# Loading and splitting the merge stage's weights during the windowed attention

### What does this kernel compute?

```python
oa = diff_attention(...)      # A: (1024, 512)
ob = latent_attention(...)    # B: (1024, 512)
oc = window_gqa(...)          # C: (1024, 512), banded windowed attention
g = jax.nn.sigmoid(gates.astype(jnp.float32)).reshape(b, s, N_BRANCH, d)
merged = g[:, :, 0] * (oa @ w_branch_a) + g[:, :, 1] * (ob @ w_branch_b) + g[:, :, 2] * (oc @ w_branch_c)
x = x + merged @ w_o          # w_branch_*: (512, 1024), w_o: (1024, 1024), all float32
h = rms_norm(x, norm_ffn_g)   # then router softmax, expert choice, experts
```

### What was edited?

The merge's 20 raw weight blocks get places of their own, the very places of their low parts, so that `w_lo` is later written over the raw block in place. They are loaded in C's tiles 1 to 6, three or four in each tile, each between two parts of the query load (SyncE's loop over the tiles is unrolled for this). Pool (GpSimd), idle in C, makes `w_hi` and `w_lo` of the first nine blocks during C. The other eleven are split by ACT and DVE in the merge as before, since their `w_hi` lie where C still has its buffers. The wait for C's last two output transfers moves from the end of the attention block to SyncE and ACT at the start of the merge block, and the small loads (`wr`, `gT`) go ahead of the border.

```diff
@@ attention, sync engine
+                sp.wait_ge(B["pv"], done(U_B * T))
-                merge_in.weights(sp)
-                with sp.Fori(1, T - 1) as t:
+                for t in range(1, T - 1):
+                    rows = merge_in.turns[t - 1]
                     q_bc(C, D["qc"], P, t + 1, 0)
+                    merge_in.rows(sp, rows[0:1])
                     q_bc(C, D["qc"], P, t + 1, 1)
+                    merge_in.rows(sp, rows[1:2])
                     send(C, 2 * OUT_W, t - 1, 0)
                     q_bc(C, D["qc"], P, t + 1, 2)
+                    merge_in.rows(sp, rows[2:3])
                     q_bc(C, D["qc"], P, t + 1, 3)
+                    merge_in.rows(sp, rows[3:])
                     send(C, 2 * OUT_W, t - 1, 1)
...
                 merge_in.first_tile(sp)
                 sp.wait_ge(A["sent"], landed(T))
-                for X in (B, C):
-                    for i in range(2):
-                        sp.wait_ge(X[f"sent{i}"], landed(T))
+                for i in range(2):
+                    sp.wait_ge(B[f"sent{i}"], landed(T))
@@ attention, gpsimd (at its end)
+                merge_in.split(pool)
@@ merge, places
-        late = zone(nc, 8, 104)
-        sb = zone(nc, 104, 180)
+        NEAR = 9
+        sb = zone(nc, 8, 136)
+        w_lo = [sb(f"mw_lo{i}", [P, DM], F32R) for i in range(NW)]
+        w_hi = [sb(f"mw_hi{i}", [P, DM], F32R) for i in range(NEAR)]
         o_in = sb("o_in", [P, NB * OUT_W])
         sig = [sb(f"msig{i}", [P, 512]) for i in range(3)]
+        sb = zone(nc, 136, 180)
+        w_hi += [sb(f"mw_hi{i}", [P, DM], F32R) for i in range(NEAR, NW)]
+        sb = zone(nc, 8, 88)
+        row_in = [sb(f"row_in{i}", [P, DM]) for i in range(NW)]
@@ merge, what the attention calls
+        turns = [range(0, 3), range(3, 6), range(6, 9), range(9, 12), range(12, 16), range(16, NW)]
...
+        def split_near(pool):
+            for i in range(NEAR):
+                row_landed(pool, i)
+                nc.gpsimd.tensor_copy(w_hi[i][:], row_in[i][:]).then_inc(S["near_hi"], 1)
+                pool.wait_ge(S["near_hi"], i + 1)
+                nc.gpsimd.tensor_tensor(w_lo[i][:], row_in[i][:], w_hi[i][:].bitcast(F32), ALU.subtract).then_inc(S["near_lo"], 1)
@@ load_first_tile: also the small loads
+            sp.dma_start(wr[:], w_router.rearrange("(k p) n -> p k n", p=P)).then_inc(S["small"], 16)
+            with nc.allow_non_contiguous_dma(reason="4 KB of gains, once"):
+                sp.dma_start(gT[:], g_ffn.rearrange("(k p) -> p k", p=P)).then_inc(S["small"], 16)
@@ merge, sync engine
-                for i in range(NBR, NW):
-                    if i >= NBR + 2:
-                        sp.wait_ge(S["w_lo"], i - 1)
-                    buffer, landed_in, _ = stage_of(i)
-                    sp.dma_start(buffer[:], w_rows(i)).then_inc(landed_in, 16)
@@ merge, tensor engine, branch(t, b, h)
-                        pe.wait_ge(S["w_lo"], OK * (b + 1))
+                        pe.wait_ge(S["near_lo"], min(NEAR, OK * (b + 1)))
+                        if b == 2:
+                            pe.wait_ge(S["w_lo"], NBR - NEAR)
@@ merge, scalar engine, first turn
+                for sent in c_sent:
+                    act.wait_ge(sent, landed(T))
...
-                        w_hi_of(0, OK)
                         hi_o(t, 0)
-                        w_hi_of(OK, 2 * OK)
                         hi_o(t, 1)
-                        w_hi_of(2 * OK, NBR + KT // 2)
+                        w_hi_of(NEAR, NBR + KT // 2)
@@ merge, vector engine, first turn
-                        w_lo_of(0, OK)
                         lo_o(t, 0)
-                        w_lo_of(OK, 2 * OK)
                         lo_o(t, 1)
-                        w_lo_of(2 * OK, NBR)
-                        dve.wait_ge(S["w_lo"], NBR)
+                        w_lo_of(NEAR, NBR)
```

More of the change, by code:

```diff
@@ L1762, in _, with __init__ @@
                 sweep(dve, [(0, sub_c), (8, o_c)], U_C, T, peel_last=True)
-        return [s for group in (L, A, B, C) for s in group.values()]
+        return C["sent0"], C["sent1"]
 class MergeIn:
-    def __init__(self, weights, first_tile):
-        self.weights, self.first_tile = weights, first_tile
+    def __init__(self, rows, turns, split, first_tile):
+        self.rows, self.turns, self.split, self.first_tile = rows, turns, split, first_tile
 def merge(nc, flags, ident, x, w_branch, w_o, g_ffn, w_router, x2_out, aff, D, attention_first):
@@ L1804, in merge, with row_landed @@
         neg_half = sb("mneg_half", [P, 1])
-        sb = zone(nc, 56, 104)
-        row_in = [sb(f"row_in{i}", [P, DM]) for i in range(NBR)]
         ssq, var, rs, top, neg, den, rden = (few[:, i:i + 1] for i in range(7))
-        S = {n: flags.enter_context(nc.semaphore("m_" + n)) for n in "rows_in o_in sig0 sig1 sig2".split()}
-        def stage_of(i):
-            return (row_in[i], S["rows_in"], NBR) if i < NBR else ((x2, hT)[i % 2], S[f"w_in{i % 2}"], (i - NBR) // 2 + 1)
+        S = {n: flags.enter_context(nc.semaphore("m_" + n)) for n in
+             "rows0 rows1 rows2 rows3 rows4 near_hi near_lo small o_in sig0 sig1 sig2".split()}
+        turns = [range(0, 3), range(3, 6), range(6, 9), range(9, 12), range(12, 16), range(16, NW)]
+        group_of = [i // 3 if i < NBR else 4 for i in range(NW)]
+        def row_landed(eng, i):
+            eng.wait_ge(S[f"rows{group_of[i]}"], 16 * group_of.count(group_of[i]))
         halves = [slice(512 * h, 512 * h + 512) for h in range(2)]
@@ L1822, in w_rows, with load_rows @@
             return w_o[i * P:(i + 1) * P, :]
-        def load_rows(sp):
-            for i in range(NBR):
-                sp.dma_start(row_in[i][:], w_rows(i)).then_inc(S["rows_in"], 16)
+        def load_rows(sp, rows):
+            for i in rows:
+                sp.dma_start(row_in[i][:], w_rows(i)).then_inc(S[f"rows{group_of[i]}"], 16)
+        def split_near(pool):
[4 more added lines that the diff above has]
+                nc.gpsimd.tensor_tensor(w_lo[i][:], row_in[i][:], w_hi[i][:].bitcast(F32), ALU.subtract).then_inc(S["near_lo"], 1)
         def load_first_tile(sp):
@@ L1833, in load_first_tile @@
                 sp.dma_start(sig[k][:], tile_of(D["sig"][:, 512 * k:512 * k + 512], 0)).then_inc(S[f"sig{k}"], 16)
-        attention_first(MergeIn(load_rows, load_first_tile))
+            sp.dma_start(wr[:], w_router.rearrange("(k p) n -> p k n", p=P)).then_inc(S["small"], 16)
+            with nc.allow_non_contiguous_dma(reason="4 KB of gains, once"):
+                sp.dma_start(gT[:], g_ffn.rearrange("(k p) -> p k", p=P)).then_inc(S["small"], 16)
+        c_sent = attention_first(MergeIn(load_rows, turns, split_near, load_first_tile))
         S.update({n: flags.enter_context(nc.semaphore("m_" + n)) for n in
-             ("small consts w_in0 w_in1 w_hi w_lo x_in o_tr oT_hi oT_lo br mul mrg m_tr mT_hi mT_lo wo x2 out_sent sq var rs "
+             ("consts w_hi w_lo x_in o_tr oT_hi oT_lo br mul mrg m_tr mT_hi mT_lo wo x2 out_sent sq var rs "
              "h2 h2_sent h_tr hT rt bias exp den aff").split()})
@@ L1860, in _ @@
                     sp.sem_inc(S[n], 16 * CREDIT)
-                sp.dma_start(wr[:], w_router.rearrange("(k p) n -> p k n", p=P)).then_inc(S["small"], 16)
-                with nc.allow_non_contiguous_dma(reason="4 KB of gains, once"):
-                    sp.dma_start(gT[:], g_ffn.rearrange("(k p) -> p k", p=P)).then_inc(S["small"], 16)
+                for sent in c_sent:
+                    sp.wait_ge(sent, landed(T))
                 def load_sig(t, i):
@@ L1898, in turn @@
                         sp.wait_ge(S["h_tr"], done(2 * t))
-                        if isinstance(t, int) and t == 0:
-                            sp.wait_ge(S["w_lo"], NW)
                         sp.dma_start(x2[:], tile_of(x, t)).then_inc(S["x_in"], 16)
@@ L1963, in w_out @@
                 def w_out(t):
-                    pe.wait_ge(S["w_lo"], NW)
+                    pe.wait_ge(S["w_lo"], NW - NEAR)
                     pe.wait_ge(S["mT_lo"], done(2 * t + 2))
@@ L2024, in _ @@
                 nc.scalar.preload_act_table_set(TABLE_EXP)
+                for sent in c_sent:
+                    act.wait_ge(sent, landed(T))
                 def w_hi_of(a, b):
                     for i in range(a, b):
[L2028 to L2032, removed]
+                        row_landed(act, i)
+                        nc.scalar.activation(w_hi[i][:], row_in[i][:], ACT.Copy).then_inc(S["w_hi"], 1)
                 def hi_o(t, b):
@@ L2060, in turn @@
                     if last:
-                        act.wait_ge(S["w_lo"], NW)
                         act.wait_ge(S["x2"], done(2 * before + 2))
@@ L2082, in w_lo_of @@
                     for i in range(a, b):
-                        dve.wait_ge(S["w_hi"], i + 1)
-                        nc.vector.tensor_tensor(w_lo[i][:], stage_of(i)[0][:], w_hi[i][:].bitcast(F32), ALU.subtract)\
```

(5 more changed lines are left out.)

### What does the profiler show before the change?

The page is one execution under the profiler, slowest core; times in us unless marked ns, Lnnn a source line. Parts: engine busy times, 40 slices in busy tenths (PEclk is TensorE's granted clock), DMA queues, the critical chain, the costliest instruction groups (busy, mean ns, idle before and its releaser), DMA issues. The chain is left out here.

```text
span 2161.0 us, 31719 instructions
## 1 busy us (share of the span) xinstructions
PE 1958.9 (91%) x10106; PEld 1637.8 (76%) x10106; DVE 1357.2 (63%) x2061; ACT 1089.5 (50%) x1542; POOL 161.1 (7%) x158
## 2 busy tenths in 40 slices
PE   7999999999998898899979779998059999999997
PEld 7877777888886777688869668887048888888885
DVE  4346544120003887899965543443989999999994
ACT  4355544221112776566657611110147888888784
POOL 3300002000000000000000000000011211111110
PEclk9999999999998999999999899999579999999998
DMA  4146578343521532101144343331469999999993
GB/s 156 36 110 177 142 191 241 117 137 105 221 72 58 176 92 73 34 32 39 40 148 137 99 155 117 133 119 69 165 226 393 398 395 398 388 399 397 400 395 96
DMA packets 210005, 393.18 MB, mean 182 GB/s; under 512 B 32616, under 2 KB 111720, under 8 KB 209264
## 3 DMA queue, kind: packets, MB, share of 16 engines
q1 hardware_dynamic: 205184, 374.98, 49.1%
q0 software_dynamic: 4752, 17.30, 3.1%
HBM read 317.21 MB, written 75.01 MB: 181 GB/s over the span
## 5 line engine op out<-in xcount | busy, mean ns | idle before, releaser
L2450 DVE TENSOR_TENSOR e_lo<-raw,e_hi 128x1024 fp32r<-128x1024 f32 x384 | 463.5, 1267 | 34.8 <-ACT e_hi L2404 32.9
L2404 ACT ACTIVATE e_hi<-raw 128x1024 fp32r<-128x1024 f32 x384 | 389.2, 1066 | 46.8 <-PE Gps L2342 17.6
L786 DVE TENSOR_TENSOR WL<-w_raw,WH 128x1024 fp32r<-128x1024 f32 (+1 forms) x52 | 61.9, 1193 | 250.1 <-ACT WH L576 250.1
L1025 PE MATMUL PB<-WH,hT_hi 128*128 128x512 f32 x448 | 174.3, 389 | 0.0
L1026 PE MATMUL PB<-WL,hT_hi 128*128 128x512 f32 x448 | 174.3, 389 | 0.0
L1027 PE MATMUL PB<-WH,hT_lo 128*128 128x512 f32 x448 | 174.3, 389 | 0.0
L671 ACT ACTIVATE p_out<-PB 128x512 f32<-128x512 f32 x64 | 38.3, 598 | 248.2 <-PE PB L1027 229.5
L957 PE MATMUL PB<-hT_hi,WH 128*128 128x512 f32 (+1 forms) x368 | 122.7, 394 | 7.0 <-ACT nstat L665 5.0
L1396 PE MATMUL PS<-kb,q 96*128 96x512 f32 x384 | 105.6, 411 | 9.7 <-ACT e L1528 8.5
L959 PE MATMUL PB<-hT_lo,WH 128*128 128x512 f32 (+1 forms) x368 | 113.3, 368 | 0.0
L961 PE MATMUL PB<-hT_hi,WL 128*128 128x512 f32 (+1 forms) x368 | 112.5, 366 | 0.0
(11 more groups left out here) (330 smaller groups left out, 4393.4 us busy)
## 6 DMA issues: line engine op xcount, KB each, us to landing
raw<-in_w_exp_gate SPq DMA_DIRECT2D x128, 512.0 KB, 5.5
raw<-in_w_exp_up SPq DMA_DIRECT2D x128, 512.0 KB, 6.8
raw<-in_w_exp_down SPq DMA_DIRECT2D x128, 512.0 KB, 5.9
w_raw<-in_w_in SPq DMA_DIRECT2D x47, 512.0 KB, 4.9
s_sig<-p_out SPq DMA_DIRECT2D x48, 256.0 KB, 2.0
msig<-s_sig SPq DMA_DIRECT2D x48, 256.0 KB, 3.0
q<-s_qa SPq DMA_DIRECT2D x32, 256.0 KB, 4.2
q<-s_qc SPq DMA_DIRECT2D x32, 256.0 KB, 2.7
```

Of the source, the lines that this page charges most:

```text
L1025: nc.tensor.matmul(bank, top, WH[:, w, cols], start=(k == 0), stop=False)
L2404: nc.scalar.activation(e_hi[s % SPLIT][:], raw[(KT + SLOTS * j + s) % RAW][:], ACT.Copy).then_inc(S["w_hi"], 1)
L2450: nc.vector.tensor_tensor(e_lo[s % SPLIT][:], raw[at][:], e_hi[s % SPLIT][:].bitcast(F32), ALU.subtract)\
```

### How fast was the old version?

| what | value |
|---|---|
| median of 3 runs | 2162.89 us |
| the profiled execution, its own time | 2162.81 us |
| its span | 2161.0 us |
| mean granted TensorE clock | 0.954 |
| PE busy over the span | 1958.9 us (91%) |
| DVE / ACT / POOL busy over the span | 63% / 50% / 7% |
| in C, from 1180 to 1200 us: PE, DVE, ACT, POOL busy | 20.00, 13.19, 17.03, 0.00 us of 20 |
| idle of PE in C before L1440, released by the DMA of q | 10.0 us, once |
| first matmuls of C, B's last tile sending | about 1112 us |
| last matmul of C / first of merge | 1211.5 / 1220.56 us |

### Did it help?

The kernel now needs 0.81% less time.

The kernel takes 2143.28 us after the change (median of 4 runs, 2141.81 to 2146.99) against 2161.72 us before (4 runs): the ratio is 0.9919, 95% interval 0.9903 to 0.9935. It is faster by 18.4 us, where 31 us were forecast.

A forecast was written before the change was run, and what follows sets the result against it. TensorE was taken as the limit in C, and as fed by VectorE behind the border. Savings of 12.7 + 18 + 0.5 = 31 us, all on the path, gave 2132 us, range 2123 to 2144 us.

The forecast's parts named there:

- The queries' wait and the slow restart: In C: TensorE's 10.03 us wait for queries behind 6 MB of weights and its lower-clock restart go, saving 12.7 us.
- TensorE is busy throughout: Whole path: TensorE is busy throughout before and after, so all savings count in full, 31 us.
- DVE, 13.19 of 20 us busy in C, should absorb some slowing by Pool: In C: VectorE, busy 13.19 of 20 us, has room for some slowing by GpSimd; no cost was put on it.
- its way to a slower kernel: In C: GpSimd slows VectorE until it is the limit, C stretches 40 us or more, about 2172 us; slower 0.02.
- GpSimd's own work: In C: two GpSimd operations near 2.41 us per block, 43 us for nine, with some 70 us before the border.
- The border: Merge's first transposes to second tile's first branch: fewer VectorE splits, data in place, 43.8 us becomes about 25.5, 18 us saved.
- The earlier small loads: At the border: the small loads are issued about 1 us earlier, giving another 0.5 us.

### Why was the prediction partly wrong?

The direction was right and the size was not: 31 us were forecast, 18.4 measured. The main cause of the shortfall: while GpSimd (Pool) splits weights during the windowed attention C, its operations of 1.04 and 2.38 us hold up 128x4 operations of VectorE (DVE) with two SBUF inputs (0.16 us, now up to 2.22 us) until they end, and ScalarE (ACT) and TensorE (PE) wait behind them. This lengthens C by about 11 us: C takes 98.31 us with the change, 87.39 us with the same split cut into pieces of 128 columns, 87.32 us with GpSimd writing the tiles but reading nothing, and 86.90 us without any GpSimd work.

**The queries' wait and the slow restart, 12.7 us.** The prediction took TensorE's 10.03 us of waiting for queries behind 6 MB of weights, and 2.7 us of matmuls at the lower clock after it, as won. As for the loads this holds: with the loads alone, C fell from 100.39 to 86.90 us, 13.5 us. In the changed kernel itself only 2.08 us were left of it, since GpSimd's work took 11.4 us back (98.31 - 86.90, loads alone): 5.9 us more idle of TensorE and 5.5 us more busy time for the same 704 matmuls. The 5.5 us go with the clock: over C the granted clock was 0.92 in the changed kernel and 0.97 with the loads alone. TensorE was idle for 2.09 us until 1138.24 us, and the granted clock was 0.83 from 1140 to 1150 us; it was idle for 2.78 us until 1165.00 us, and the clock was 0.83 from 1160 to 1180 us. Between them, with an idle stretch of 1.06 us until 1151.58 us, it was 1.00 from 1150 to 1160 us, and it was 1.00 from 1180 to 1200 us, where GpSimd had finished. Of the two levels, 1.2 and 2.4 GHz, a part of each of the two stretches at 0.83 ran at the lower. So the prediction's reason for adding its terms up in full, that TensorE is busy throughout, did not hold in C.

**The step that failed: "DVE, 13.19 of 20 us busy in C, should absorb some slowing by Pool".** A share of busy time says how much work fits in, not how long a single operation may be late. Four small operations stand in a row in VectorE's queue, three for the bias of four heads and one for the divisor of an earlier group, and the exponentials of the next group begin only after the division of outputs behind them. GpSimd's operations come in series of six, each less than 0.1 us after the one before, so that several of the row are held in turn: 0.72, 0.95 and 2.10 us in one case. ScalarE then waited up to 3.7 us for VectorE and TensorE up to 2.8 us for ScalarE. Three rows lost 3.29, 2.47 and 3.96 us in their four operations, and TensorE was idle for 2.09, 1.06 and 2.78 us behind them. With GpSimd's operations cut into pieces of 128 columns, GpSimd was busy for 47.48 us instead of 30.34, and yet C took 87.39 us: none of these small operations took longer than 0.49 us, no row lost more than 1.07 us, and TensorE did not wait behind them. The prediction had named GpSimd's slowing of VectorE as its way to a slower kernel, by 40 us and through VectorE becoming the limit. It came at a quarter of that size (11 us) and by another mechanism: VectorE was far from the limit, busy for 63.57 us of C's 98.31, waits included, and its lateness at a few points was enough. GpSimd's own work was estimated too high, 43 us instead of 30.34: the cast takes 1.04 us, not 2.41.

The Trainium skill has this on the page "SBUF — State Buffer", section "Who interferes with whom": a VectorE instruction with two SBUF inputs contends with a GpSimd instruction that reads SBUF, "not with one that only writes it"; by the section "Summary: rules for kernel authors" of the same page the one that is issued second is blocked until the first is finished. The runs agree on every point that they touch: all eight held operations end within 0.03 us of the end of a GpSimd operation, a reciprocal with one SBUF input stays at 0.18 us inside a GpSimd cast, operations whose big input is in PSUM stay at 0.42 and 0.56 us, and with memsets in place of cast and subtraction none is held. The section "Who interferes with whom" also says that transfers by DMA do not contend with the engines; the loads alone, with the transfer rate in C up from 157 to 230 GB/s, left VectorE's and ScalarE's busy times in C as they were (54.10 and 70.45 us; 54.22 and 70.33 before).

**The border, 18 us.** The mechanism was right and the size nearly: from the first transposes to the second tile's first branch 43.82 us became 27.25, a gain of 16.6 us. The prediction, following VectorE's queue, had 25.5 us for the latter, 1.8 us too few, and so 18 us of gain. The nine splits that GpSimd took over are 7.2 us of the 16.6 (without them the stretch is 34.47 us); the other 9.4 us (43.82 - 34.47) are already there with the loads alone, mostly from the eight `w_o` blocks being in place instead of staged one by one: before the change ScalarE waited 8.61 us for such a block (until 1240.86 us), VectorE behind it, and TensorE's wait of 9.46 us before the third branch is 2.00 us with the loads alone. So the GpSimd part, as made, costs 11.4 us in C and brings 7.2 us at the border: with the loads alone the kernel takes 2139.68 us, 3.6 us less than with the whole change (2143.28 us). The intervals of these two overlap; the balance rests on the stretches. Cut into pieces, the same work costs C 0.5 us, and the kernel takes 2133.61 us.

**The earlier small loads, 0.5 us.** They gave 0.2 us from C's last division to the first transposes (8.60 to 8.39 us). The last of them was issued 0.8 us earlier after that division (3.37 us instead of 4.17), but its issue took 1.11 us instead of 0.58.

**The rest.** The stretches that the change doesn't touch differ by -1.42 us before C and by +1.98 us after the merge's first tile. The part before C varies between 1108.84 and 1111.57 us over five kernels that do the same there. The part after it is 896.62 us before the change, 896.92 us with GpSimd only writing, and 898.60 to 898.95 us in the three others. Whether this has a cause stays open; it was not tried.

The sum as measured: 2.1 in C, 16.6 and 0.2 at the border, 1.4 and -2.0 elsewhere make the 18.3 us between the spans.

### What carries over to other kernels?

Before work is given to an idle GpSimd, list VectorE's operations in that stretch that read two tensors from SBUF, and ask where their results are awaited: the smallest of them can cost nearly as much as the longest GpSimd operation, and several in a row can each be held once. If they lie on the way to the engine that sets the pace, cut GpSimd's operations into pieces so short that a whole row of waits stays within that engine's slack; here (1.07 us at most against some 1.2 us) that cost half again as much GpSimd time and won about 10 us. An operation that grows from 0.16 to 2 us with the same shape is a wait that the profile records as busy time, and the min/median/max of its tile shows it where a mean hides it.

### What did the runs show of the hardware beyond what was expected?

- A 128x4 VectorE operation with two SBUF inputs took up to 2.22 us instead of 0.16 beside a GpSimd operation of 2.37 us on 1024 columns, and was recorded as busy all the time.
- GpSimd's cast, with a single SBUF input, holds such operations as well as its subtraction does (0.95 us beside a cast of 1.03 us).
- On 128x1024 float32, GpSimd took 1.04 us for a cast to fp32r, 2.38 us for a subtraction, 0.95 us for a memset; a subtraction on 128x128 took 0.46 us.
- The twenty loads of 512 KB put one by one between the queries cost C nothing that can be seen: no wait for a query is left in it, and with the loads alone TensorE is idle for 1.01 us of C's 86.90.
